# First projection units on unnormalised input, with the root applied to their results; loads reordered; pooling branch on GpSimd

**Trace summary.** One profiled execution on the slowest core, in us unless ns is written; L12 is line 12 of the kernel. 1 busy time (PEld: TensorE's weight loads), 2 busy tenths in 40 slices (PEclk: granted clock), 3 DMA queues, 4 the chain that ended last, 5 costly groups with the idle time before them and its releaser, 6 DMA issues.

```text
span 2093.1 us, 26695 instructions
## 1 busy us (share of the span) xinstructions
PE 1989.0 (95%) x8972; PEld 1571.6 (75%) x8972; DVE 1428.5 (68%) x2205; ACT 963.5 (46%) x1402; POOL 22.5 (1%) x41
## 2 busy tenths in 40 slices
PE   5999999999999999999999999999997989999997
PEld 5987888877776777766667888888875668888885
DVE  5995444567999765857756888873486568888533
ACT  4566433446777324466664433332354453333321
POOL 0000000001000000000000000000001000000000
PEclk9999999999999999999999999999998999999998
DMA  4220233326999135300002332333331023333332
GB/s 158 82 75 7 91 100 90 96 85 233 353 358 342 62 101 163 109 1 1 1 2 81 91 100 90 98 93 110 100 109 38 1 101 92 99 90 99 101 101 80
DMA packets 65272, 219.05 MB, mean 105 GB/s; under 512 B 9440, under 2 KB 10624, under 8 KB 65056
## 3 DMA queue, kind: packets, MB, share of 16 engines
q1 hardware_dynamic: 59856, 210.77, 30.8%
q10 hardware_dynamic: 5328, 7.15, 1.3%
HBM read 209.04 MB, written 2.10 MB: 101 GB/s over the span
## 4 chain that ended last, share of the span: by engine, by line
PE 77%; DVE 13%; ACT 4%; issue 3%; DMA 1%; ACTq 1%; DVEq 0%; SPq 0%
PE psum L922 54%; PE psum L1322 5%; PE psum L1493 2%; DVE sig L2794 2%; DVE w_lo L2571 2%; PE psum L1248 2%; PE psum L1295 1%; PE psum L1629 1%; PE psum L1305 1%; PE psum L1084 1%; PE psum L1429 1%; PE psum L1476 1%; PE psum L1474 1%; PE psum L1490 1%; DMA raw<-stream 1%
## 5 line engine op out<-in xcount | busy, mean ns | idle before, releaser
L922 PE MATMUL psum<-x_hi,w_hi 128*128 128x512 f32 (+1 forms) x1408 | 513.7, 379 | 14.2 <-DVE x_lo L2605 6.6
L922 PE MATMUL psum<-x_lo,w_hi 128*128 128x512 f32 (+1 forms) x1408 | 512.6, 378 | 0.0
L922 PE MATMUL psum<-x_hi,w_lo 128*128 128x512 f32 (+1 forms) x1408 | 510.1, 376 | 0.0
L2571 DVE TENSOR_TENSOR w_lo<-raw,w_hi 128x1024 fp32r<-128x1024 f32 x243 | 296.1, 1221 | 192.6 <-ACT w_hi L1725 192.0
L1725 ACT ACTIVATE w_hi<-raw 128x1024 fp32r<-128x1024 f32 x243 | 255.5, 1054 | 198.7 <-DMA raw<-stream 198.1
L922 PEld LDWEIGHTS psum<-x_hi,w_hi 128*128 128x128 f32 x1408 | 258.4, 189 | 71.5 <-issue 9.1
L922 PEld LDWEIGHTS psum<-x_lo,w_hi 128*128 128x128 f32 x1408 | 257.9, 189 | 51.8 <-issue 1.4
L922 PEld LDWEIGHTS psum<-x_hi,w_lo 128*128 128x128 f32 x1408 | 258.2, 189 | 50.2
L922 PE MATMUL psum<-hid_hi,w_hi 128*128 128x512 f32 x624 | 246.0, 394 | 6.5 <-DVE w_lo L2571 5.7
L922 PE MATMUL psum<-hid_lo,w_hi 128*128 128x512 f32 x624 | 245.5, 393 | 0.0
L922 PE MATMUL psum<-hid_hi,w_lo 128*128 128x512 f32 x624 | 244.8, 392 | 0.0
(11 more groups left out here) (608 smaller groups left out, 3016.0 us busy)
## 6 DMA issues: line engine op xcount, KB each, us to landing
raw<-stream SPq DMA_DIRECT2D x251, 512.0 KB, 3.5
raw<-experts SPq DMA_DIRECT2D x70, 512.0 KB, 5.3
raw_more<-experts SPq DMA_DIRECT2D x68, 512.0 KB, 5.4
staged<-staged ACTq DMA_DIRECT2D x84, 64.0 KB, 3.3
resid<-x_fm SPq DMA_DIRECT2D x4, 528.0 KB, 6.9
out_fm<-resid SPq DMA_DIRECT2D x4, 512.0 KB, 2.9
consts<-consts_in SPq DMA_DIRECT2D x1, 1373.0 KB, 14.0
kv_pairs<-kv_even_odd ACTq DMA_DIRECT2D x4, 256.0 KB, 4.8
```

Source lines behind the costliest of these rows:

```text
L922: last = pe.matmul(o, wt[:, slot, k * P:(k + 1) * P], m[part], start=start and p == 0, stop=stop and p == 2, skip_group_check=True)
L2571: dve.tensor_tensor(w_lo[:, slot, :], raw[:, slot, :], w_hi[:, slot, :].bitcast(F32), ALU.subtract)\
```

**Timings so far.**

| quantity | value |
|---|---|
| median of three runs | 2096.18 us |
| the profiled execution's own time | 2094.96 us |
| span of the profile | 2093.1 us |
| TensorE busy in the span | 1989.0 us (95%) |
| VectorE busy in the span | 1428.5 us (68%) |
| ScalarE busy in the span | 963.5 us (46%) |
| GpSimd busy in the span | 22.5 us (1%), x41 |
| TensorE idle from 26 to 260 us, by the waits view | 6.6 us once (on `x_lo`, its first unit), then 1.8, 1.5, 1.1 and 0.9 us |
| pitch of `normed` on VectorE between two chunks (starts at 31.21 and 32.63 us) | 1.42 us |
| one evacuation of a pair of banks to `a_pad` by ScalarE at 63.90 us | 0.61 us |
| granted TensorE clock, 20 to 30 us | 0.67 |
| granted TensorE clock, 30 to 40 us | 0.99 |

**Task.**

```python
def first_block(x, meta, norm1_g, w_in, ...):
    h = jnp.concatenate([m, x], axis=1)              # 528 tokens x 1024
    u = rms_norm(h, norm1_g[l])                      # h * rsqrt(mean(h*h) + EPS) * g
    h = h + mixer_layer(u, w_in[l], ...)
    ...

def mixer_layer(u, w_in, ...):
    p = u @ w_in
    a, bv, bg, q, k, v, fg, gates = jnp.split(p, ...)
    ya = pool_mixer(a, pool_w, pool_b, pool_scale) @ w_out_a   # running means over 2, 4, 8, 16 tokens, minus a
    yb = conv_module(bv, bg, conv_w, ...) @ w_out_b            # bv * sigmoid(bg), causal convolution of 31 taps
    yc = forgetting_attention(heads(q), heads(k), heads(v), logf) @ w_out_c
    ...
```

**Patch.** The input is copied with its gain but without the root into the buffers of high and low parts (`early_x`); the first four units (`bv`, `bg`) multiply those, and VectorE multiplies their results in PSUM by the reciprocal root (`rooted`); ScalarE's sigmoid on `bg` then works in place. The sum of squares on TensorE (`gathered_sum`) is put ahead of the last chunk of the first two units. The normalised parts are still formed, for all units from `pool` on. The first gains, input chunks and two weight units are loaded first. GpSimd forms the low part of weight unit 1, and the whole pooling branch (sums and means), which VectorE did amid the convolution.

```diff
@@ -191,10 +191,11 @@
     N_ALONE += _count
-X0 = {"n1": 0, "n2": C, "na0": 2 * C, "nf0": 3 * C, "na1": 4 * C, "nf_1": 5 * C}
+X0 = {_name: _i * C for _i, _name in enumerate(("early", "n1", "n2", "na0", "nf0", "na1", "nf_1"))}
 HID0 = {"pool": 0, "conv": 2, "merge": 4, "ffn0": 12, "ffn1": 12 + FC}
 SQ0 = {"n1": 0, "ln": C, "n2": C + 2, "nf1": 2 * C + 2, "nf0": 3 * C + 2, "na1": 4 * C + 2, "nf_1": 5 * C + 2, "nfin": 6 * C + 2}
+POOLED0 = 4
 SUMS = {"n1": 2, "ln": 2, "n2": 2, "nf1": 2, "nf0": 2, "na1": 2, "nf_1": 2, "nfin": 2}
 S0 = {_name: sum(list(SUMS.values())[:_i]) for _i, _name in enumerate(SUMS)}
 ADD0 = {_name: _i * (C - 2) for _i, _name in enumerate(("n1", "n2", "nf0", "na1", "nf_1", "nfin"))}
@@ -244,7 +245,7 @@
 ROPE0 = {"rope2": 1, "q3a": 13, "k3": 17, "q3b": 18}
 TURN0 = {"rope2": 0, "q3a": 12, "k3": 16, "q3b": 17}
-DONE0 = {"fg": 0, "router": 1, "nf1": 2, "ffn0": 4, "ffn1": 4 + FC}
+DONE0 = {"bg": 0, "fg": 2, "router": 3, "nf1": 4, "ffn0": 6, "ffn1": 6 + FC}
 def build(nc, stream, experts, x_in, vecs_in, consts_in, invcnt_in, iota_in, out):
@@ -654,7 +655,7 @@
         def first_squares(c):
-            return SQ[:, 0, :] if c == 0 else (SQ[:, 1, :], TS[:, 0, :], TS[:, 1, :])[(c - 1) % 3]
+            return SQ[:, c, :] if c < 2 else TS[:, c % 2, :]
         def turning_order(count):
@@ -756,11 +757,15 @@
         @block.sync
         def _(sp):
-            sp.dma_start(vecs[:, :], vecs_in).then_inc(vecs_loaded, 16)
+            sp.dma_start(vecs[:, 0:C], vecs_in[:, 0:C]).then_inc(x_loaded[0], 16)
+            sp.dma_start(H[:, 0:2, :], x_in[:, 0:2, :]).then_inc(x_loaded[0], 16)
+            for s in range(2):
+                sp.dma_start(raw[:, s, :], stream[s, :, :]).then_inc(raw_loaded[s], 16)
+            for i in range(1, 4):
+                sp.dma_start(H[:, 2 * i:2 * i + 2, :], x_in[:, 2 * i:2 * i + 2, :]).then_inc(x_loaded[i], 16)
             sp.dma_start(consts[:, 0:2 * P], consts_in[:, 0:2 * P]).then_inc(ones_loaded, 16)
-            for i in range(4):
-                sp.dma_start(H[:, 2 * i:2 * i + 2, :], x_in[:, 2 * i:2 * i + 2, :]).then_inc(x_loaded[i], 16)
-            for s in range(SLOTS):
+            sp.dma_start(vecs[:, C:], vecs_in[:, C:]).then_inc(vecs_loaded, 16)
+            for s in range(2, SLOTS):
                 sp.dma_start(raw[:, s, :], stream[s, :, :]).then_inc(raw_loaded[s], 16)
             sp.dma_start(inv[:, :, :], invcnt_in).then_inc(inv_loaded, 16)
             sp.dma_start(consts[:, 2 * P:], consts_in[:, 2 * P:]).then_inc(consts_loaded, 16)
@@ -865,6 +870,31 @@
             pool.memset(route[:, :, :, :], 0.0).then_inc(pads_zeroed, 1)
             pool.memset(V1[:, :, :, HD:2 * HD].rearrange("p t c n -> p (t c) n"), 1.0).then_inc(fforms_set, 1)
+            pool.wait_ge(hi_split, 2)
+            pool.tensor_tensor(w_lo[:, 1, :], raw[:, 1, :], w_hi[:, 1, :].bitcast(F32), ALU.subtract).then_inc(split_ready, 1)
+
+            a, b = 16, 16 + T1
+            pool.wait_ge(pads_zeroed, 7)
+            pool.wait_ge(lin_free, R["in1"] + 6)
+            pool.tensor_tensor(sum2[:, :, a:b], apad[:, :, a:b], apad[:, :, a - 1:b - 1], ALU.add).then_inc(pooled, 1)
+            pool.wait_ge(pooled, 1)
+            pool.tensor_tensor(sum4[:, :, a:b], sum2[:, :, a:b], sum2[:, :, a - 2:b - 2], ALU.add).then_inc(pooled, 1)
+            pool.wait_ge(pooled, 2)
+            pool.tensor_tensor(sum8[:, a:b], sum4[:, 1, a:b], sum4[:, 1, a - 4:b - 4], ALU.add).then_inc(pooled, 1)
+            pool.wait_ge(pooled, 3)
+            pool.tensor_tensor(sum2[:, 1, a:b], sum8[:, a:b], sum8[:, a - 8:b - 8], ALU.add).then_inc(pooled, 1)
+            pool.wait_ge(inv_loaded, 16)
+
+            pool.wait_ge(x_ready, X0["n1"] + C)
+            for c, (low_, high) in enumerate(((sum2[0:HD, 0, a:b], sum4[HD:P, 0, a:b]), (sum8[0:HD, a:b], sum2[HD:P, 1, a:b]))):
+                done = POOLED0 + 3 * c
+                pool.wait_ge(pooled, done)
+                pool.tensor_tensor(TS[0:HD, c, :], low_, inv[0:HD, c, :], ALU.mult).then_inc(pooled, 1)
+                pool.wait_ge(pooled, done + 1)
+                pool.tensor_tensor(TS[HD:P, c, :], high, inv[HD:P, c, :], ALU.mult).then_inc(pooled, 1)
+                pool.wait_ge(pooled, done + 2)
+                pool.tensor_tensor(TS[:, c, :], TS[:, c, :], apad[:, c, a:b], ALU.subtract).then_inc(pooled, 1)
+
             pool.wait_ge(lin_done, L0["pool"] + 2)
             for a, b, value in ((0, 1, 0.0), (1, 3, -1.0), (3, HD + 1, 0.0), (HD + 1, HD + 3, -1.0), (HD + 3, P, 0.0)):
                 pool.memset(MAXF[:, :, a:b], value).then_inc(fforms_set, 1)
@@ -947,13 +977,15 @@
                 if marks:
                     mm.then_inc(unit_used if ends else lin_done, 1)
-            def two_units(n, r, t, src, ready):
+            def two_units(n, r, t, src, ready, ahead_of_last=None):
                 pe.wait_ge(split_ready, n + 2)
                 take_pair(r)
                 take_pair(r + 1)
                 for k in range(KC):
+                    if ahead_of_last and k == KC - 1:
+                        ahead_of_last()
                     pe.wait_ge(ready[0], ready[1] + k + 1)
                     hi, lo = src(k)
@@ -1131,11 +1163,15 @@
             pe.wait_ge(ones_loaded, 16)
-            gathered_sum("n1", T1)
+            def early_x(k):
+                return o_hi(k, T1), o_lo(k, T1)
+
             r = R["in1"]
-            two_units(U["bv"], r, T1, x_of(T1), (x_ready, X0["n1"]))
+            two_units(U["bv"], r, T1, early_x, (x_ready, X0["early"]), lambda: gathered_sum("n1", T1))
             for n in range(U["bg"], U["v1"]):
-                unit(n, n % SLOTS, r + n - U["bv"], (r + n - U["bv"]) % PAIRS, T1, x_of(T1))
+                early = n < U["bg"] + 2
+                unit(n, n % SLOTS, r + n - U["bv"], (r + n - U["bv"]) % PAIRS, T1, early_x if early else x_of(T1),
+                     (x_ready, X0["n1"]) if n == U["bg"] + 2 else None)
             token_units(U["v1"], R["v1"], 4, T1, x_of(T1), 4)
             for c in range(2):
@@ -1144,7 +1180,7 @@
                 pe.wait_ge(consts_loaded, 16)
-                pe.wait_ge(pooled, c + 1)
+                pe.wait_ge(pooled, POOLED0 + 3 * (c + 1))
                 pe.matmul(pair(r)[:, 0, :], const("poolw", P, start=c * P), TS[:, c, META:T1], start=True, stop=True).then_inc(lin_done, 1)
             for c in range(4):
                 n, r = U["k1"] + c, R["k1"] + c
@@ -1774,12 +1810,14 @@
                 act.activation(shaped(TS[:, 2, 0:t], t), result(r % PAIRS, t), ACT.Sqrt, bias=vec("eps"), scale=1.0 / width)\
                    .then_inc(lin_free, 1)
-            def high_parts(count0, t, hi):
+            def high_parts(count0, t, hi, after={}):
                 for c in range(C):
                     act.wait_ge(y_ready, count0 + c + 1)
                     act.activation(hi(c), TS[:, c % 2, 0:t], ACT.Copy).then_inc(hi_ready, 1)
+                    if c in after:
+                        after[c]()
             def x_hi(t):
                 return lambda c: XH[:, c, T1 - t:T1]
@@ -1854,33 +1892,40 @@
                     between(count - 1)
-            act.wait_ge(vecs_loaded, 16)
-            act.wait_ge(pads_zeroed, 7)
-            root_table()
+            act.wait_ge(x_loaded[0], 32)
             for c in range(C):
-
-                act.wait_ge(x_loaded[c // 2], 16)
+                if c:
+
+                    act.wait_ge(x_loaded[c // 2], 32 if c < 2 else 16)
+                act.activation(o_hi(c, T1), H[:, c, :], ACT.Copy, scale=vec("norm1", c)).then_inc(hi_ready, 1)
+                if c == 0:
+                    high_weights(0)
+                    high_weights(1)
                 if c > 3:
                     act.wait_ge(sq_added, ADD0["n1"] + c - 3)
                 act.activation(first_squares(c), H[:, c, :], ACT.Square).then_inc(sq_ready, 1)
-            for n in range(2):
-                high_weights(n)
+            act.wait_ge(vecs_loaded, 16)
+            root_table()
+            high_weights(2)
+            high_weights(3)
             root("n1", R["n1"], T1, D)
-            high_parts(X0["n1"], T1, x_hi(T1))
-            for n in range(2, SLOTS):
-                high_weights(n)
             r, n = R["in1"], U["bv"]
-            for c in range(6):
+
+            def gate_values(c):
+
+                act.wait_ge(lin_free, r + 2 + c + 1)
+                act.activation(sig[:, c, :], sig[:, c, :], ACT.Sigmoid).then_inc(act_done, 1)
+
+            high_parts(X0["n1"], T1, x_hi(T1), {5: lambda: high_weights(4)})
+            high_weights(5)
+            for c in range(2):
+                gate_values(c)
+            high_weights(6)
+            for c in range(4, 6):
                 by_unit(n + c)
-                if c < 2:
-                    evacuate((r + c) % PAIRS, glu[:, c, KS - 1:KS - 1 + T1], T1)
-                elif c < 4:
-                    evacuate((r + c) % PAIRS, sig[:, c - 2, :], T1, ACT.Sigmoid)
-                else:
```

(87 more changed lines are left out.)

**Outcome.** The edit hardly moved the run time (-0.19%).

The changed kernel takes 2091.96 us, the median of 17 runs, against 2095.72 us for the kernel before in the same comparison: a ratio of 0.9981 with a 95% interval of 0.9974 to 0.9989. That is faster by 3.8 us, which is clear of the noise; it is less than half of the 9 us forecast, but inside the stated range.

What follows compares the result with a forecast made beforehand. The prediction took TensorE to bound the stretch: its `pool` units would start at 42 to 43 us instead of 51.5, about 9 us earlier, with nothing taken off for GpSimd's pooling, giving 2087 us, range 2082.5 to 2093.

Steps and rivals of the forecast that it cites:

- the 9 us forecast: Whole kernel: `pool` units start at 42 to 43 us instead of 51.5, about 9 us earlier; chance of faster 0.75.
- That TensorE could start at about 12 us instead of 27: Front: input and two weight units there at about 8 us, one high part and GpSimd's low part put the first unit at 12.
- the root becomes a wait of some 4 us: Ahead of the `pool` units: `bg` ends at 38.3 us, the root's path at about 42.2; TensorE idles some 4 us.
- the terms named for the path from the sum of squares to there: Sum's end 24.8 us, root 0.7, reciprocal 3.45, scaled results 1.4, six chunks at 1.42, third result 0.7, low part 1.2: about 42.2.
- about 1 us had been allowed: Behind the root's wait: TensorE may pay about 1 us in clock.
- That TensorE bounds the stretch and is dense behind that: From 27.06 to 260 us TensorE idles under 6 us; behind the `pool` units' start it is dense.
- That VectorE sheds 8 us of pooling and keeps up: Convolution stretch: VectorE sheds about 8 us of pooling, starts its convolution 4 to 5 us earlier and so keeps up.
- That GpSimd is just in time at twice VectorE's time, and costs nothing: GpSimd pools from about 56 to 75 us, at twice VectorE's 8 us, ahead of ScalarE's rows; nothing taken off.
- The sentence on the other side: GpSimd takes three to four times VectorE's time, blocks ScalarE, slows VectorE; 9 us given back, 2096 us; same 0.21, slower 0.04.

**Why the prediction was right at the front and wrong in the total.**

The main cause: GpSimd's pooling instructions hold up VectorE's convolution steps, which cost VectorE 10.7 us where 8.3 us of pooling had been taken off it, and so VectorE, not TensorE, decides when this stretch ends. The forecast had put nothing down for that. With the pooling back on VectorE alone, the convolution ended 2.0 us earlier than in the changed kernel. With GpSimd busy for the same 18 us but only writing, TensorE reached the router (the stage ahead of the experts, at 435.49 us before) 12.3 us earlier than before the change, against 3.3 us in the changed kernel.

- **That TensorE could start at about 12 us instead of 27, behind the low part that GpSimd forms: right in time, not in what came last.** It started at 12.02 us. GpSimd's low part took 2.35 us, close to the estimate of twice VectorE's 1.22, and was done at 11.31. The last wait was for the load of the constants with the matrix of ones, which TensorE's code still awaits ahead of its first product.
- **That the root becomes a wait of some 4 us and the `pool` units start at 42 to 43 us: right, in part by luck.** TensorE was idle 3.28 us and went on at 42.34 us. But the terms named for the path from the sum of squares to there (24.8, then 0.7, 3.45, 1.4, six times 1.42, 0.7 and 1.2) add up to 40.8 us and not to 42.2. The measured path took as long as these terms within 0.5 us; it began 1.1 us later, with the root at 25.91 us, and the two together made up for the slip. Ten pairs of products behind the wait then ran up to 0.44 us apart, with the granted clock at 0.83 over 40 to 50 us, and were some 1.6 us slower than at full clock; about 1 us had been allowed. The gain at the first `pool` result was 8.0 us (50.04 against 58.02).
- **That TensorE bounds the stretch and is dense behind that: wrong.** In the trace before, TensorE sat idle 1.5 us for the last convolution step, and 0.9 us for the low part of unit 11. These waits are small, but they say that TensorE came to the same place before VectorE was done, so a further lead of 8 us can only wait there unless VectorE's work shrinks or starts as much earlier. VectorE began its convolution at 50.49 instead of 56.17 us, 5.7 us earlier (4 to 5 had been forecast), so the rest depended on VectorE having less to do. With memsets on GpSimd it had, and there TensorE was dense as forecast: the 12.3 us at the router are about the 8 us of the front and the 4.2 us of waits (1.83 for ScalarE, 0.88 and 1.52 for VectorE) that the kernel before has in this stretch.
- **That VectorE sheds 8 us of pooling and keeps up: wrong.** The pooling did leave VectorE (8.3 us: 4.1 of sums and 4.2 of means), but seven convolution steps took 13.17 us instead of 5.47, the low part of unit 8 took 2.21 instead of 1.23, and four more steps 5.08 instead of 3.11: together 10.7 us more. The sum for VectorE is -5.7 - 8.3 + 10.7 = -3.3 us, and the end of the convolution moved from 131.73 to 128.44 us, which is 3.3; the measured time fell by 3.8.
- **That GpSimd is just in time at twice VectorE's time, and costs nothing: the time was right, the cost was not, and this is the term of the sum that failed.** Its ten instructions ran from 56.67 to 75.24 us, 18.6 us for VectorE's 8.3, as the 56 to 75 us allowed. ScalarE was not held up by them: its rows behind the pooling began at 82.95 us, 7.7 us after the last of the ten, and not at 75 as forecast, since TensorE's wait had made the unit ahead of them late. But where nothing was taken off, VectorE's neighbouring instructions grew by 10.7 us, and TensorE came 9.0 us later to the router than with memsets on GpSimd (432.18 against 423.16 us). The sentence on the other side did name a slower VectorE, but tied it to a GpSimd three to four times slower than VectorE; at 2.2 times, the slowing was there in full.
- **Where the lost 5 us show.** TensorE's visible loss is a wait of 4.8 us at its eighth unit and some 2.2 us at the lower clock behind it. That is a symptom: with the low part of that unit moved six convolution steps forward, the wait was gone, one of 6.3 us stood at the next unit, and the kernel took 2092.62 us, no less than the changed one.

How the two engines hold each other up is narrowed down by three kernels. They are the changed one, one with memsets on GpSimd, and one with GpSimd reading another buffer. Convolution steps, which read two buffers in the on-chip memory (SBUF), took 0.75 us with GpSimd idle and no more than 0.753 us under GpSimd's memsets; under its two-input instructions their median was 1.69 us, close to the 1.7 us from one such GpSimd instruction to the next, as if each step had to wait for one of them; that is read from two numbers and was not tested by itself. With GpSimd reading another buffer altogether the median was 1.69 us again, so neighbouring addresses are not the reason.

The Trainium skill, page "SBUF — State Buffer", section "Who interferes with whom", says that a VectorE instruction with two SBUF inputs contends with a GpSimd instruction that reads SBUF, but not with one that only writes it. The traces agree on both halves: 1.69 us under reads, 0.75 us under memsets. The Trainium skill, page "GPSIMD Engine Reference", section "Engine selection", calls GpSimd about twice as slow for elementwise work with two inputs; the 2.35 us against 1.22 us for one low part agree.

**What to carry to other kernels.**

A short wait on a second engine at the end of a stretch, even of 1.5 us in 75, says that the first engine has no room for a lead there: before giving the first engine a lead, sum up the second one's chain to that point. Work moved to GpSimd is not free for VectorE when both read the on-chip memory with two inputs: here 8.3 us moved away cost 10.7 us in longer neighbours, while under 18 us of pure memsets no convolution step was longer. A wait that a reordering moves by one unit without moving the end is a symptom; read the position of a later fixed point instead of the sum of waits.

**What was not expected of the hardware.**

The times wander behind the router by as much as the change is worth. All kernels have the same work from the router's first transposes to the first product with the slots. The table shows the times of both in the profiled executions, and the granted clock around them comes from the windows view.

| kernel | router, us | slots, us | between, us |
|---|---|---|---|
| before | 435.49 | 448.51 | 13.0 |
| changed | 432.18 | 445.20 | 13.0 |
| pooling back on VectorE | 430.27 | 447.81 | 17.5 |
| GpSimd with memsets | 423.16 | 440.82 | 17.7 |
| unit 8 earlier | 433.31 | 446.33 | 13.0 |
| GpSimd reading elsewhere | 434.56 | 447.57 | 13.0 |

The windows view of the kernel with the pooling back on VectorE has for that place (busy TensorE, weight loads, VectorE, ScalarE, GpSimd, then granted clock and DMA):

```profile
430.00:435.00 5.00, 4.72 (x35) 4.69 (x35) 2.59 (x13) 4.72 (x9) 0.00 (x0) 0.80 0.56 206
435.00:440.00 5.00, 5.00 (x25) 5.00 (x25) 2.99 (x18) 3.00 (x3) 0.00 (x0) 0.50 0.00 0
```

and the changed kernel:

```profile
430.00:435.00 5.00, 4.23 (x31) 3.35 (x30) 0.96 (x5) 4.20 (x9) 0.00 (x0) 1.00 0.61 211
435.00:440.00 5.00, 4.91 (x44) 4.76 (x43) 4.24 (x24) 5.00 (x6) 0.00 (x0) 1.00 0.01 2
```

All of them wait 0.77 us for ScalarE just ahead of the router's transposes. In the kernel with the pooling back on VectorE the granted clock then fell from 2.4 to 1.2 GHz (0.80 as the mean of 430 to 435 us, 0.50 behind it) with TensorE busy for 4.72 and then 5.00 of 5 us; in the changed kernel, busy for 4.23 and 4.91, it stayed at 2.4 GHz there. With GpSimd reading elsewhere it stayed at 2.4 GHz from 435 to 440 us too, with TensorE busy for 5.00 of 5 us. Why some of the kernels lose the clock there and others do not is open. The kernel with memsets shows 0.57 for 425 to 430 us and 0.50 behind. These two lost 4.5 and 4.6 us. The timed runs of the kernel with the pooling back on VectorE lie in three groups, 2085.3 to 2086.8, 2090.2 to 2091.5 and 2094.9 to 2095.5 us; the profiled one, with the 4.5 us loss, was at 2095.26. That the groups are this clock effect is likely, but only one of them has a trace. The loss also fits the kernel with memsets, which was 12.3 us ahead at the router, 7.7 us at the slots, and 7.1 us faster at the end of its profiled execution (8.6 us by the medians). It does not account for every difference: the kernel with GpSimd reading elsewhere was 0.9 us ahead at both points and 2.7 us at the end.
